# Gate and up of two feed-forward networks as one Strassen step, weight sums on GpSimd, row sums on VectorE

## The chip, the cores and the metric

The kernel runs on one core of one Trainium2 chip. The metric is the device time of one execution in microseconds; before the change three runs took 2273.12, 2274.82 and 2277.91 us, median 2274.82. The arithmetic is fp32 throughout: a product of two fp32 matrices is made of three passes of TensorE over operands that are split into a high part (rounded to the fp32r format) and the low rest.

## The reference

One inference step of a decoder layer for 1056 rows (1024 of a prompt, 32 of eight samples) of 1024 channels:

```python
h = h + 0.5 * swiglu(rmsnorm(h, g_ff1), w1_gate, w1_up, w1_down)
mix = token_mix(rmsnorm(h, g_mix), ...)      # projection, attention, convolution, output projection
h = h + mix
h = h + 0.5 * swiglu(rmsnorm(h, g_ff2), w2_gate, w2_up, w2_down)
gate = sigmoid(rmsnorm(h, g_ple) @ w_pg + b_pg)
h = h + gate * (p @ w_pp)                    # then a last rmsnorm

def swiglu(x, wg, wu, wd):
    return (silu(x @ wg) * (x @ wu)) @ wd
```

The two networks have D_FF = 2816 hidden channels; w_gate and w_up are 1024 x 2816 and w_down is 2816 x 1024. They are the bulk of the arithmetic.

## The kernel before

Channels lie on the 128 partitions, rows along the free dimension. The 1056 rows are three blocks of RB = 352 (`NRB` = 3), the 1024 channels KC = 8 chunks. `h` stays in SBUF. The norm's gain is applied before the split (`gain_high` on ScalarE, `gain_low` on VectorE, into `n_hi` and `n_lo`), its 1/root only behind the matmuls (`rstd`). All engines run their own list of instructions in order, tied by semaphores; nothing is planned at run time, and the order of each list is written by hand.

A feed-forward network is `ffn` with a `body` for each of GROUPS = 11 groups of 256 hidden channels, the middle ones in a loop. Weights come in slots of 128 x 1024 from `wstream` through two buffers `raw`, are rounded by ScalarE (`high`, L941) and split by VectorE (`low`, L1418) into one of six ring places. Per group TensorE makes six hidden tiles (three row blocks, two chunks): `contract` for gate and for up, each 8 chunks x 3 passes of `split_product` (L507 to L509) into two PSUM banks. Then, row block by row block, `down`: 8 output tiles of 2 x 3 matmuls each, through the four PSUM banks 4 to 7 in turn. VectorE scales gate and up by `rstd` (L1481), ScalarE applies silu (L981), VectorE multiplies (L1487), ScalarE rounds (L986) and VectorE splits the hidden tile (L1493); `add_tile` (L1463) adds each down tile into `h`. `down` of one row block stands between the hidden tiles of the next ones, and the last group's `down` stands beside the first row block's next norm (`squares`, `norm_sum`, `norm_root`, `norm_recip`, `norm_scale`, `norm_high`, `norm_low`).

GpSimd does no arithmetic in the networks; elsewhere it squares three tiles (L482) and scales the last rows (L489, L495). The order around the change is set by the in-order queues of PE, ScalarE and VectorE and, for weights, by SP, which loads the next slot when the last split of a buffer is counted.

```python
def split_product(out, w_h, w_l, x_h, x_l, first, last):
    nc.tensor.matmul(out, w_l, x_h, start=first, stop=False)
    nc.tensor.matmul(out, w_h, x_l, start=False, stop=False)
    return nc.tensor.matmul(out, w_h, x_h, start=False, stop=last)
```

Of the kernel before, what the change touches and what calls it, by code (L numbers as in the profile page):

```python
# [30 lines left out]
RAW = 2  # L31
# [9 lines left out]
PLE_RING = {"pp0": 4, "g0": 5, "g1": 0, "g2": 1, "g3": 2, "pp1": 3, "g4": 5, "g5": 0, "g6": 1, "g7": 2}  # L41
N_ALL = N_PLE + len(PLE_ORDER)
FF2_RING = N_FF2 % RING
# [23 lines left out]
T_FF1 = 0  # L67
T_WIN = T_FF1 + 6 * GROUPS
T_FF2 = T_WIN + CC * NRB
T_PLE = T_FF2 + 6 * GROUPS  # L70
# [26 lines left out]
Z_PAIR = 7  # L97

# [37 lines left out]
GLU_TAPS = (0, 0, 0, 3, 4, 2, 0, 4, 4, 2, 2, 3)  # L136
TAPS_AT = 3 * (2, 2, 3, 3, 3, 4, 4, 7) + (2, 2, 3, 3, 3, 3, 0, 0)
# [17 lines left out]
def program(nc, wstream, pairw, wpe_d, wn_d, ukT_d, xT, hist, gains, trig, ident_d, tri_d, smask_d, cache,  # L155
# [18 lines left out]
    ptab = sb(ctx, "ptab", [1, DEC_B * N_PAGES], i32)  # L174
# [33 lines left out]
    gu = sb(za, "gu", [P, 2, 2, RB])  # L208
    sq = sb(za, "sq", [P, KC, RB])
    red = sb(za, "red", [P, RB])  # L210
    rstd = sb(za, "rstd", [P, NRB, RB])
    n32 = sb(za, "n32", [P, KC, RB])
    za.close()
    zb = scope()
# [29 lines left out]
    zn = scope()  # L244
    n_hi = sb(zn, "n_hi", [P, KC, ROWS], f32r)
# [5 lines left out]
    ring = {}  # L251
    raw = [sb(zr, f"raw{i}", [P, 1024]) for i in range(RAW)]
    for i in (2, 3, 0, 1, 4, 5):
        ring[i] = sb(zr, f"whi{i}", [P, 1024], f32r), sb(zr, f"wlo{i}", [P, 1024], f32r)
    whi, wlo = ([ring[i][x] for i in range(RING)] for x in range(2))
    zr.close()
    zy = scope()
    sb(zy, "pad_y1", [P, RAW * 1024 + 8 * 1024])
# [8 lines left out]
    q = sb(zc, "q", [NOPE + ROPE, 2, SEQ])  # L267
    k = sb(zc, "k", [NOPE + ROPE, 2, SEQ])
    pw = [sb(zc, f"pw{i}", [P, PW]) for i in range(2)]
    qn = sb(zc, "qn", [P, PAIRS * NEW])  # L270
    sb(zc, "pad_r1", [P, 6 * 1024 - 4 * SEQ - 2 * PW - PAIRS * NEW])
    V = sb(zc, "V", [P, QB, P])
    pr = sb(zc, "pr", [P, 2, 2, SEQ])
    SS = sb(zc, "SS", [P, PAST + NEW])
# [19 lines left out]
    x_in = [sem(f"x_in{r}") for r in range(1, NRB)]  # L294
# [11 lines left out]
    hid_high, hid_ready = sem("hid_high"), sem("hid_ready")  # L306
    sq_ready, sq_half, sq_summed = sem("sq_ready"), sem("sq_half"), sem("sq_summed")
# [31 lines left out]

    def load_tile(eng, n, pg):  # L340
# [20 lines left out]
    def _(sp):  # L361
# [4 lines left out]
        for r in range(1, NRB):  # L366
            sp.wait_ge(w_split, r)
            sp.dma_start(raw[r - 1][:, :], wstream[r + 1]).then_inc(raw_in[r - 1], 16)
            sp.dma_start(h[:, :, rows(r)], xT[:, :, rows(r)]).then_inc(x_in[r - 1], 16)
# [3 lines left out]
        sp.dma_start(ptab[:, :], ptab_d).then_inc(const_in, 16)  # L373

        with sp.Fori(1, (N_WO - RAW) // RAW) as g:
            for s in range(RAW):
                sp.wait_ge(w_split, RAW * g + s + 1)
                sp.dma_start(raw[s][:, :], wstream[RAW * g + s + RAW]).then_inc(raw_in[s], 16)
# [14 lines left out]
        sp.wait_ge(const_in, 4 * 16)  # L393
# [110 lines left out]
    def _(pe):  # L504
# [1669 lines left out]
```

## Time and profile before

| | |
|---|---|
| median of three runs | 2274.82 us |
| profiled execution, its own time (span, first to last instruction) | 2279.2 us |
| TensorE busy | 2206.4 us, 97% |
| VectorE busy | 1237.1 us, 54% |
| ScalarE busy | 644.5 us, 28% |
| GpSimd busy | 105.7 us, 5% |
| mean granted TensorE clock | 0.985 of 2.4 GHz |

The page gives no time around the span; the span is itself above all three timed runs. Matmuls are pipelined, so that the sum of their records is more than TensorE's busy time; the pace is read from how many start in a stretch. A line number can be that of a helper which many places call.

### The profile page before, as it was taken

The numbers are of one execution on the slowest core, as the hardware profiler recorded it, in microseconds if no ns is written. First come the engines' busy times: TensorE is split into PE (matmuls) and PEld (weight loads), VectorE is DVE, ScalarE is ACT, GpSimd is POOL, SyncE is SP. The second block draws the span as 40 slices with busy tenths as digits, with TensorE's granted clock in tenths as the row PEclk, the third lists the DMA queues.
The fourth block names the chain that finished last, engine by engine and source line by source line (L and its number), as shares of the span: only waits on it lengthen the run. The fifth ranks groups of instructions, "written<-read, shape, count | busy, mean of one in ns | idle before, by whom it ended". The sixth has DMA issues, their size and how long they took to land.

```text
span 2279.2 us, 35787 instructions
## 1 busy us (share of the span) xinstructions
PE 2206.4 (97%) x14180; PEld 2099.6 (92%) x14180; DVE 1237.1 (54%) x1823; ACT 644.5 (28%) x1071; POOL 105.7 (5%) x160
## 2 busy tenths in 40 slices
PE   8999999999999999989989899999999999999995
PEld 8999999999999999866656799999999999999995
DVE  7544444444445766577786655444444444435756
ACT  6111211211212423145556433111121121122524
POOL 0000000000000000012232100000000000000002
PEclk9999999999999999989999999999999999999998
DMA  4111111111111232046455311111111111111202
GB/s 155 56 47 46 37 37 55 55 46 39 44 37 56 77 104 100 24 118 120 127 162 148 124 38 44 50 56 46 46 37 37 55 55 40 43 46 37 84 19 76
DMA packets 62824, 149.39 MB, mean 66 GB/s; under 512 B 12177, under 2 KB 34146, under 8 KB 62482
## 3 DMA queue, kind: packets, MB, share of 16 engines
q1 hardware_dynamic: 53330, 121.13, 17.3%
q0 software_dynamic: 8176, 25.54, 4.0%
q10 hardware_dynamic: 1232, 1.54, 0.2%
q8 instruction: 58, 0.95, 0.2%
q14 instruction: 28, 0.23, 0.0%
HBM read 137.76 MB, written 10.42 MB: 65 GB/s over the span
## 4 chain that ended last, share of the span: by engine, by line
PE 86%; DVE 9%; ACT 4%; issue 1%; DMA 1%; DVEq 0%; POOLq 0%; POOL 0%; SPq 0%; ACTq 0%
PE ps L507 26%; PE ps L509 26%; PE ps L508 26%; PE ps L602 2%; PE ps L684 2%; DVE cacc L1760 1%; DVE stat L1819 1%; PE ps L698 1%; PE ps L709 1%; PE ps L617 1%; ACT pr L1184 1%; DVE rstd L1435 1%; PE ps L525 0%; DVE pr L1832 0%; PE ps L740 0%
## 5 line engine op out<-in xcount | busy, mean ns | idle before, releaser
L507 PE MATMUL ps<-n_hi,wlo 128*128 128x352 f32 x2832 | 924.2, 326 | 16.5 <-DVE n_lo L1456 9.9
L509 PE MATMUL ps<-n_hi,whi 128*128 128x352 f32 x2832 | 914.9, 323 | 0.0
L508 PE MATMUL ps<-n_lo,whi 128*128 128x352 f32 x2832 | 912.8, 322 | 0.0
L507 PEld LDWEIGHTS ps<-n_hi,wlo 128*128 128x128 f32 x2832 | 534.7, 189 | 20.9 <-issue 11.6
L508 PEld LDWEIGHTS ps<-n_lo,whi 128*128 128x128 f32 x2832 | 536.1, 189 | 2.5 <-issue 0.2
L509 PEld LDWEIGHTS ps<-n_hi,whi 128*128 128x128 f32 x2832 | 536.1, 189 | 0.0
L1481 DVE TENSOR_TENSOR gu<-ps,rstd 128x704 f32<-128x704 f32 x132 | 117.6, 891 | 502.3 <-PE ps L509 502.2
L981 ACT ACTIVATE gu<-gu 128x352 f32<-128x352 f32 x132 | 65.7, 498 | 1078.7 <-DVE gu L1481 1078.5
L507 PE MATMUL ps<-hid_hi,wlo 128*128 128x352 f32 x1104 | 358.6, 325 | 2.8 <-DVE h L1463 2.8
L509 PE MATMUL ps<-hid_hi,whi 128*128 128x352 f32 x1104 | 355.9, 322 | 0.0
L508 PE MATMUL ps<-hid_lo,whi 128*128 128x352 f32 x1104 | 355.1, 322 | 0.0
L1463 DVE SCALAR_TENSOR_TENSOR h<-ps,h 128x352 f32<-128x352 f32 x552 | 274.4, 521 | 147.9 <-PE ps L509 146.6
L1418 DVE TENSOR_TENSOR wlo<-raw,whi 128x1024 fp32r<-128x1024 f32 x164 | 201.9, 1243 | 40.6 <-ACT whi L941 40.6
L507 PEld LDWEIGHTS ps<-hid_hi,wlo 128*128 128x128 f32 x1104 | 207.6, 188 | 5.8 <-DVE h L1463 3.4
L508 PEld LDWEIGHTS ps<-hid_lo,whi 128*128 128x128 f32 x1104 | 208.3, 189 | 0.0
L509 PEld LDWEIGHTS ps<-hid_hi,whi 128*128 128x128 f32 x1104 | 208.2, 189 | 0.0
L941 ACT ACTIVATE whi<-raw 128x1024 fp32r<-128x1024 f32 x164 | 167.4, 1046 | 89.3 <-DMA raw<-in_wstream 51.7
L1760 DVE SCALAR_TENSOR_TENSOR cacc<-vext,gain,cacc 128x1024 f32<-128x1024 f32 x96 | 121.7, 1288 | 0.0
L1493 DVE TENSOR_TENSOR hid_lo<-gu,hid_hi 128x352 fp32r<-128x352 f32 x132 | 69.2, 525 | 73.4 <-ACT hid_hi L986 73.4
L1487 DVE TENSOR_TENSOR gu<-gu 128x352 f32<-128x352 f32 x132 | 69.3, 525 | 72.2 <-ACT gu L981 72.2
L986 ACT ACTIVATE hid_hi<-gu 128x352 fp32r<-128x352 f32 x132 | 65.7, 498 | 80.8 <-DVE gu L1487 80.8
L684 PE MATMUL ps<-k,q 96*128 96x512 f32 (+3 forms) x192 | 76.9, 511 | 7.0 <-ACT pr L1184 7.0
(181 smaller groups left out, 1386.3 us busy)
## 6 DMA issues: line engine op xcount, KB each, us to landing
raw<-in_wstream SPq DMA_DIRECT2D x167, 512.0 KB, 3.6
tT<-in_cacheT SPq DMA_DIRECT2D x64, 144.0 KB, 3.2
tT<-in_cacheT POOLq DMA_DIRECT2D x64, 144.0 KB, 3.3
tN<-in_cache SPq DMA_DIRECT2D x64, 128.0 KB, 2.9
tN<-in_cache POOLq DMA_DIRECT2D x64, 128.0 KB, 3.1
hsave<-h POOLq DMA_DIRECT2D x3, 1408.0 KB, 6.7
h<-hsave SPq DMA_DIRECT2D x3, 1408.0 KB, 12.7
h<-in_xT SPq DMA_DIRECT2D x2, 1408.0 KB, 8.9
```

The costliest lines, as they stand in the source:

```text
L507: nc.tensor.matmul(out, w_l, x_h, start=first, stop=False)
L508: nc.tensor.matmul(out, w_h, x_l, start=False, stop=False)
L509: return nc.tensor.matmul(out, w_h, x_h, start=False, stop=last)
L684: nc.tensor.matmul(psf[:, hh * 1024 + c:hh * 1024 + e], q[:, hh, i * P:(i + 1) * P], k[:, hh, c:e], start=True, stop=(e < w))
L941: nc.scalar.activation(whi[ring][:, :], raw[n % RAW][:, :], ACT.Copy).then_inc(w_hi, 1)
L981: nc.scalar.activation(gu[:, t % 2, 0, :], gu[:, t % 2, 0, :], ACT.Silu).then_inc(act_gate, 1)
L1418: nc.vector.tensor_tensor(wlo[ring][:, :], raw[n % RAW][:, :], whi[ring][:, :].bitcast(f32), ALU.subtract)\
L1463: nc.vector.scalar_tensor_tensor(out=h[:, o, rows(r)], in0=ps[:, 4 + y % 4, 0:RB], scalar=factor, in1=h[:, o, rows(r)], op0=ALU.mult, op1= ...
L1481: nc.vector.tensor_tensor(gu[:, t % 2, :, :], ps[:, b:b + 2, 0:RB], rstd[:, t // 2:t // 2 + 1, :].broadcast_to([P, 2, RB]), ALU.mult)\
L1487: nc.vector.tensor_tensor(gu[:, t % 2, 1, :], gu[:, t % 2, 1, :], gu[:, t % 2, 0, :], ALU.mult)\
L1493: nc.vector.tensor_tensor(hid_lo[:, f, rows(r)], gu[:, t % 2, 1, :], hid_hi[:, f, rows(r)].bitcast(f32), ALU.subtract).then_inc(hid_ready, 1)
L1760: last = nc.vector.scalar_tensor_tensor(out=out, in0=src, scalar=w, in1=written[c][1], op0=ALU.mult, op1=ALU.add)
```

## The change

Each network's gate and up are made in units. A unit is one weight matrix's two chunks of 128 hidden channels for all 1056 rows. The weight block (two chunks by two halves of the 1024 channels) is A11, A12, A21, A22; the rows are two pairs (528 rows each) of two sides (264 rows), and the gained rows' channel halves by sides are B11, B21, B12, B22. Seven products of 4 chunks replace eight, in the form with intermediate sums: the sums of A are made by GpSimd for every unit (`weight_sums`), those of B by VectorE once for each network (`operand_sum`: T1 to T4). Seven operands, split into XH and XL for two pairs, take the place of `n_hi` and `n_lo`. Some products add onto a bank which has been copied out meanwhile (`take` on ScalarE, `add_bank` on VectorE), so that a unit waits for these reads; four quarters of the rows (`QUADS`) then pass through scaling, silu, multiplying and splitting. Weight blocks are 128 x 512 in a ring of four. A group is gate, `down` of the group before, up; the first group has no `down` ahead, and the last `down` (`down_last`) stands alone at the end. The next norm follows it. `hsave`, page table and constants are loaded at other places in the queues, and counts of semaphores follow.

The core of the diff (the first `up_steps` is ScalarE's, the second VectorE's; the last list is VectorE's for the first unit of the first network, and the second network has such a list in another order):

```diff
+HALF = RB * NRB // 4
+PAIR_ROWS = 2 * HALF
+KH = KC // 2
+BLK = KH * P
+BLKS = 4
+PRODUCTS = 7
+UNIT_OPERANDS = ("B11", "B21", "T2", "T3", "T1", "T4", "B22")
+UNIT_BANKS = (0, 4, 0, 2, 0, 2, 0)
+UNIT_OPENS = (True, True, False, True, False, False, False)
+FF_UNITS = 2 * GROUPS
+FF_BLOCKS = FF_UNITS * PRODUCTS + 4 * GROUPS
+X_ORDER = ([("B11", 0), ("B21", 0), ("T2", 0), ("T3", 0), ("T1", 0), ("B22", 0), ("T4", 0),
+            ("B11", 1), ("B21", 1), ("T2", 1), ("T3", 1), ("T1", 1), ("T4", 1), ("B22", 1)],
+           [("B11", 0), ("B21", 0), ("B11", 1), ("B21", 1), ("T2", 0), ("T2", 1), ("T3", 0),
+            ("B22", 0), ("T3", 1), ("T1", 0), ("T1", 1), ("T4", 0), ("T4", 1), ("B22", 1)])
+SUM_ORDER = ([("T1", 0), ("T2", 0), ("T3", 0), ("T4", 0), ("T1", 1), ("T2", 1), ("T3", 1), ("T4", 1)],
+             [("T1", 0), ("T3", 0), ("T2", 0), ("T1", 1), ("T2", 1), ("T4", 0), ("T3", 1), ("T4", 1)])
...
+        def weight_sums(a, n, y=None):
+            if y is not None:
+                pool.wait_ge(one_ready, count(a.i, 2 * DOWN, y))
+            elif a.u:
+                pool.wait_ge(prod, count(a.i, 28, PRODUCTS * a.u - 1))
+            if a.u:
+                pool.wait_ge(blk_ready, count(a.i, 36, a.m))
+            pool.wait_ge(raw_in[0], count(a.i, 96, 16 * (n // RAW + 1)))
+            pool.wait_ge(raw_in[1], count(a.i, 96, 16 * (n // RAW + 1)))
+            w = (a.slot + 2) % BLKS
+            nc.gpsimd.tensor_tensor(bsum[w][:, :], A21, A22, ALU.add).then_inc(s_made, 1)
+            pool.wait_ge(s_made, count(a.i, 20, 5 * a.u + 1))
+            nc.gpsimd.tensor_tensor(bsum[w][:, :], bsum[w][:, :], A11, ALU.subtract).then_inc(s_made, 1)
+            pool.wait_ge(s_made, count(a.i, 20, 5 * a.u + 2))
+            nc.gpsimd.tensor_tensor(s4[:, :], A12, bsum[w][:, :], ALU.subtract).then_inc(s_made, 1)
+            if y is None and a.u:
+                pool.wait_ge(prod, count(a.i, 28, PRODUCTS * a.u))
+            nc.gpsimd.tensor_tensor(bsum[(a.slot + 3) % BLKS][:, :], A11, A21, ALU.subtract).then_inc(s_made, 1)
+            pool.wait_ge(prod, count(a.i, 28, PRODUCTS * a.u + 1))
+            nc.gpsimd.tensor_tensor(bsum[(a.slot + 4) % BLKS][:, :], A21, A22, ALU.add).then_inc(s_made, 1)
+        def group_sums(f, i, g, n0, y0):
+            weight_sums(gate_at(f, i, g), gate_raw(n0, g))
+            weight_sums(up_at(f, i, g), gate_raw(n0, g) + 4, y0 + DOWN * g)
...
+            def unit(i, m, u, slot, y=None, entry=False, sums=()):
+                for s, operand in enumerate(UNIT_OPERANDS):
+                    pe.wait_ge(blk_ready, count(i, 36, m + s + 1))
+                    if s == 0 and (i is not None or u):
+                        pe.wait_ge(dve_read, count(i, 16, 4 * u))
+                    if s == 1 and y is not None:
+                        pe.wait_ge(one_free, count(i, 2 * DOWN, 4 + y))
+                    if s in (2, 4, 5):
+                        pe.wait_ge(act_read, count(i, 12, 3 * u + {2: 1, 4: 2, 5: 3}[s]))
+                    if s == 6:
+                        pe.wait_ge(dve_read, count(i, 16, 4 * u + 2))
+                    w = (slot + s) % BLKS
+                    for p in range(2):
+                        if entry:
+                            pe.wait_ge(x_ready, len(X_ORDER[f]) * f + X_ORDER[f].index((operand, p)) + 1)
+                        for c in range(KH):
+                            last = split_product(ps[:, UNIT_BANKS[s] + p, 0:HALF], bhi[w][:, c * P:(c + 1) * P],
+                                                 blo[w][:, c * P:(c + 1) * P], XH[operand, p][:, c, :],
+                                                 XL[operand, p][:, c, :], UNIT_OPENS[s] and c == 0, c == KH - 1,
+                                                 not UNIT_OPENS[s])
+                    last.then_inc(prod, 1)
+                    if s in sums:
+                        pe.wait_ge(dve_read, 4 * u + 1)
+                        norm_sum(norm, sums[s], y0 - NRB + sums[s])
...
+            unit(None, blocks, units, 0, y=y0 - 1 if f else None, entry=True,
+                 sums={1: 0, 2: 1, 3: 2} if f == 0 else {3: 2})
+            unit(None, blocks + 7, units + 1, 3, y=y0)
+            with pe.Fori(0, (GROUPS - 1) // 2) as i:
+                for j in range(2):
+                    m, u, slot, y, g = blocks + 14 + 18 * j, units + 2 + 2 * j, 2 + 2 * j, y0 + DOWN * j, GROUPS * f + j
+                    unit(i, m, u, slot, y=y)
+                    down(i, m + 7, u, slot + 7, y, g)
+                    unit(i, m + 11, u + 1, slot + 11, y=y + DOWN)
+            m = blocks + FF_BLOCKS - 4
+            down_last(m, FF_BLOCKS - 4)
...
+        def take(a, n, b, t, q):
+            consumed(a, n)
+            nc.scalar.activation(quad(t, *q), bank_pair(b), ACT.Copy).then_inc(act_read, 1)
...
+        def up_steps(b, n, after):
+            take(b, 1, 0, U, QUADS[0])
+            sum_high(b, 4)
+            consumed(b, 2)
+            raw_high(b, 5, n + 1, 1)
+            take(b, 3, 0, U, QUADS[2])
+            hid(b, 0)
+            sum_high(b, 6)
+            take(b, 4, 2, U, QUADS[1])
+            raw_high(b, 7, n + 2, 0)
+            consumed(b, 5)
+            if after is not None:
+                raw_high(b, 8, n + 2, 1)
+                hid(b, 1)
+                sum_high(after, 2)
...
+        def sum_low(a, k):
+            ve.wait_ge(s_made, count(a.i, 20, 5 * a.u + {2: 3, 3: 4, 4: 5, 6: 3}[k]))
+            block_low(a, k, s4[:, :] if k == 6 else bsum[(a.slot + k) % BLKS][:, :])
...
+        def add_bank(a, n, b, t, q, taken):
+            consumed(a, n)
+            ve.wait_ge(act_read, count(a.i, 12, 3 * a.u + taken))
+            nc.vector.tensor_tensor(quad(t, *q), quad(t, *q), bank_pair(b), ALU.add).then_inc(dve_read, 1)
...
+        def gate_last(b):
+            consumed(b, 7)
+            ve.wait_ge(g_final, count(b.i, 8, 4 * b.g + 4))
+            nc.vector.tensor_tensor(quad(U, *QUADS[3]), bank_pair(0), quad(G, *QUADS[3]), ALU.mult).then_inc(dve_read, 1)
...
+        def up_steps(b, n, after):
+            add_bank(b, 2, 4, U, QUADS[0], 1)
+            sum_low(b, 4)
+            gate_with(b, 0)
+            raw_low(b, 5, n + 1, 1)
+            sum_low(b, 6)
+            hid_low_part(b, 0)
+            raw_low(b, 7, n + 2, 0)
+            add_bank(b, 5, 0, U, QUADS[1], 3)
+            gate_with(b, 1)
+            if after is not None:
+                raw_low(b, 8, n + 2, 1)
+            else:
+                raw_low(b, 8, n + 3, 0)
+            add_bank(b, 6, 2, U, QUADS[2], 2)
+            gate_with(b, 2)
+            hid_low_part(b, 1)
+            if after is not None:
+                sum_low(after, 2)
...
+            gate_last(t)
+            hid_low_part(t, 2)
+            sum_low(a, 3)
+            hid_low_part(t, 3)
+            add_bank(a, 2, 4, G, QUADS[0], 1)
+            sum_low(a, 4)
+            scale(a, 0)
+            raw_low(a, 5, n + 1, 1)
+            sum_low(a, 6)
+            raw_low(a, 7, n + 2, 0)
+            scale_again(a, 0)
+            add_bank(a, 5, 0, G, QUADS[1], 3)
...
+            raw_low(b, 0, n + 4, 0)
+            adds(i, y, 14, 18)
+            raw_low(b, 1, n + 4, 1)
+            adds(i, y, 18, DOWN)
+            sum_low(b, 2)
+            sum_low(b, 3)
+            up_steps(b, n + 4, after)
...
+        def gate_first_end(f, n0):
+            a, b = gate_at(f, None, 0), up_at(f, None, 0)
+            add_bank(a, 5, 0, G, QUADS[1], 3)
+            sum_low(a, 6)
+            add_bank(a, 6, 2, G, QUADS[2], 2)
+            for r in range(NRB) if f == 0 else (NRB - 1,):
+                norm_recip(2 * f, r)
+            ve.wait_ge(one_free, 4 + (Y_FF1, Y_FF2)[f])
+            for x in range(3):
+                scale(a, x)
+            raw_low(b, 0, n0 + 2, 0)
+            scale_last(a)
+            raw_low(b, 1, n0 + 2, 1)
+            for x in range(4):
+                scale_again(a, x)
+            consumed(a, 7)
...
+        first = gate_at(0, None, 0)
+        raw_low(first, 0, 0, 0)
+        operand_low(0, "B11", 0)
+        operand_low(0, "B21", 0)
+        raw_low(first, 1, 0, 1)
         norm_sum(0, 0, None)
+        operand_sum(0, "T1", 0)
+        operand_sum(0, "T2", 0)
+        operand_low(0, "T2", 0)
+        sum_low(first, 2)
+        operand_sum(0, "T3", 0)
+        operand_low(0, "T3", 0)
+        sum_low(first, 3)
+        operand_low(0, "T1", 0)
+        operand_low(0, "B22", 0)
+        operand_sum(0, "T4", 0)
+        operand_low(0, "T4", 0)
+        operand_low(0, "B11", 1)
+        operand_low(0, "B21", 1)
+        operand_sum(0, "T1", 1)
+        operand_sum(0, "T2", 1)
+        operand_low(0, "T2", 1)
+        add_bank(first, 2, 4, G, QUADS[0], 1)
+        operand_sum(0, "T3", 1)
+        norm_sum(0, 1, Y_NORM1)
+        sum_low(first, 4)
+        operand_low(0, "T3", 1)
+        operand_low(0, "T1", 1)
+        raw_low(first, 5, 1, 1)
+        norm_sum(0, 2, Y_NORM1 + 1)
+        operand_sum(0, "T4", 1)
+        operand_low(0, "T4", 1)
+        operand_low(0, "B22", 1)
```

VectorE's list at the end of the first network, and what it says of the order there (the second network's end is alike, with `gain_low` and `embed_low` in place of `norm_scale` and `norm_low`):

```diff
+        gate_first_end(0, N_FF1)
+        groups(0, N_FF1, Y_FF1)
+        y = Y_FF1 + DOWN * (GROUPS - 1)
+        for o in range(KC):
+            add_down(None, o, 0, y + o)
+        low(N_WIN, 0)
+        low(N_WIN + 1, 1)
+        norm_sum(1, 0, None)
+        for o in range(KC):
+            add_down(None, o, 1, y + KC + o)
+        norm_recip(1, 0)
+        norm_scale(1, 0, y + 2 * KC, G_MIX)
+        for o in range(4):
+            add_down(None, o, 2, y + 2 * KC + 1 + o)
+        norm_low(0)
+        for o in range(4, KC):
+            add_down(None, o, 2, y + 2 * KC + 1 + o)
+        norm_sum(1, 1, y + 2 * KC)
```

## Rows read from the trace of the kernel before

**Rows 1.** The page: busy time, share and instructions; shares of the last chain.
```profile
PE 2206.4 (97%) x14180; PEld 2099.6 (92%) x14180; DVE 1237.1 (54%) x1823; ACT 644.5 (28%) x1071; POOL 105.7 (5%) x160
...
PE 86%; DVE 9%; ACT 4%; issue 1%; DMA 1%; DVEq 0%; POOLq 0%; POOL 0%; SPq 0%; ACTq 0%
```
**Rows 2.** Busy time by stretch: stretch, length, engines, clock, DMA share, GB/s.
```profile
20.60:60.00 39.40, 39.40 (x245) 38.98 (x245) 33.28 (x43) 30.92 (x42) 0.00 (x0) 1.00 0.24 78
...
1410.00:2080.00 670.00, 670.00 (x4198) 668.80 (x4197) 297.70 (x467) 116.02 (x177) 0.00 (x0) 1.00 0.15 46
```
**Rows 3.** Groups by line and form, TensorE: busy us, mean ns, idle before.
```profile
L509 PE MATMUL ps<-n_hi,whi 128*128 128x352 f32 x2832 | 914.9, 323 | 0.0
```
**Rows 4.** The chain that ended last, at its start: start us, us, what.
```profile
9.90 0.63 PE ps L507
```
**Rows 5.** Instructions in order of time, 943.9 to 945.0: start us, us.
```profile
943.52 1.26 DVE L1733 TENSOR_TENSOR qpe<-qpe,cs 128x1056 f32<-128x1056 f32 x1
943.69 1.50 PE L602 MATMUL ps<-cq,wn 128*128 128x32 f32 x12
```
**Rows 6.** Groups by line and form, VectorE.
```profile
L1481 DVE TENSOR_TENSOR gu<-ps,rstd 128x704 f32<-128x704 f32 x132 | 117.6, 891 | 502.3 <-PE ps L509 502.2
...
L1487 DVE TENSOR_TENSOR gu<-gu 128x352 f32<-128x352 f32 x132 | 69.3, 525 | 72.2 <-ACT gu L981 72.2
...
L1435 DVE RECIPROCAL rstd<-rstd 128x352 f32<-128x352 f32 x15 | 35.3, 2352 | 10.8 <-ACT rstd L964 10.8
...
L1426 DVE TENSOR_TENSOR sq<-sq 128x1408 f32<-128x1408 f32 x14 | 22.7, 1622 | 15.2 <-ACT sq L948 15.2
...
L1428 DVE TENSOR_TENSOR sq<-sq 128x704 f32<-128x704 f32 x14 | 12.5, 892 | 0.5
```
**Rows 7.** Groups by line and form, ScalarE.
```profile
L986 ACT ACTIVATE hid_hi<-gu 128x352 fp32r<-128x352 f32 x132 | 65.7, 498 | 80.8 <-DVE gu L1487 80.8
...
L964 ACT ACT_TABLE_LOAD x13 | 16.7, 1283 | 0.2
...
L964 ACT ACTIVATE rstd<-ps,stat 128x352 f32<-128x352 f32 x15 | 8.3, 554 | 17.8 <-PE ps L525 17.7
...
L953 ACT ACTIVATE n_hi<-n 128x2816 fp32r<-128x2816 f32 x3 | 7.7, 2553 | 13.1 <-DVE n L1441 13.1
```
**Rows 8.** Order of time, VectorE, 753 to 768 us.
```profile
764.72 1.81 DVE L1463 SCALAR_TENSOR_TENSOR h<-ps,h 128x352 f32<-128x352 f32 x4
```
**Rows 9.** Line L482 of GpSimd: shortest, median and longest, ns.
```profile
L482 POOL TENSOR_TENSOR lnsq<-cacc x3: 2528/2529/3511, 1257.2 to 1262.2; 128x1408 f32<-128x1408 f32 x3
```
**Rows 10.** Order of time, VectorE and GpSimd near the end.
```profile
2250.57 6.64 POOL L489 TENSOR_TENSOR y_rows<-y_rows,rstd 128x2816 f32<-128x2816 f32 x1 [14.86 <-DVE rstd L1435]
...
2251.19 6.40 DVE L2047 TENSOR_TENSOR sq<-sq 128x352 f32<-128x352 f32 x1
```
**Rows 11.** Order of time, VectorE and GpSimd, 1260 to 1266 us.
```profile
1260.73 6.02 DVE L1418 TENSOR_TENSOR wlo<-raw,whi 128x1024 fp32r<-128x1024 f32 x2
...
1262.16 3.51 POOL L482 TENSOR_TENSOR lnsq<-cacc 128x1408 f32<-128x1408 f32 x1
```
**Rows 12.** Short stretches, TensorE alone: length, busy, granted clock, DMA share, GB/s.
```profile
762.60:765.20 2.60, 0.07 (x1) 1.00 0.00 0
765.60:768.90 3.30, 3.30 (x13) 0.50 0.06 7
...
2242.00:2243.90 1.90, 0.16 (x2) 1.00 0.00 0
2244.40:2247.80 3.40, 3.40 (x22) 1.00 0.00 0
```
**Rows 13.** The chain that ended last, 748 to 766 us.
```profile
749.72 4.05 DVE n L1441 x8
...
758.74 3.09 DVE n_lo L1449
```
**Rows 14.** The page, DMA issues: KB each, median us to landing.
```profile
raw<-in_wstream SPq DMA_DIRECT2D x167, 512.0 KB, 3.6
```

More of the change, by code:

```diff
@@ new lines, in _ @@
+        sum_high(first, 3)
+        operand_high(0, "T3", 0)
+        operand_high(0, "T1", 0)
+        operand_high(0, "B22", 0)
+        operand_high(0, "T4", 0)
+        squares(0, 0, x0_in[KC // 2 - 1], 16)
+        for c in range(KC):
+            act.wait_ge(x1_in[c // KH], 16)
+            b_chunk(1, G_FF1, c)
+            if c == KH - 1:
+                operand_high(0, "B11", 1)
+        operand_high(0, "B21", 1)
+        operand_high(0, "T2", 1)
+        take(first, 1, 0, G, QUADS[0])
@@ new lines, in _ @@
+        squares(0, 1, x1_in[1], 16)
+        sum_high(first, 4)
+        operand_high(0, "T3", 1)
+        operand_high(0, "T1", 1)
+        consumed(first, 2)
+        raw_high(first, 5, 1, 1)
+        squares(0, 2, x1_in[1], 16)
+        take(first, 3, 0, G, QUADS[2])
+        take(first, 4, 2, G, QUADS[1])
+        act.wait_ge(one_ready, Y_FF1)
+        operand_high(0, "T4", 1)
+        operand_high(0, "B22", 1)
+        sum_high(first, 6)
+        for r in range(NRB):
+            norm_root(r, Y_NORM1 + r)
@@ new lines, in _ @@
+        operand_high(1, "B21", 1)
+        sum_high(first, 2)
+        operand_high(1, "T2", 0)
+        operand_high(1, "T2", 1)
+        sum_high(first, 3)
+        operand_high(1, "T3", 0)
+        take(first, 1, 0, G, QUADS[0])
+        squares(2, 2, one_free, 4 + wo_y((7, 2)) + 1)
+        operand_high(1, "B22", 0)
+        operand_high(1, "T3", 1)
+        sum_high(first, 4)
+        take(first, 3, 0, G, QUADS[2])
+        operand_high(1, "T1", 0)
+        operand_high(1, "T1", 1)
+        consumed(first, 2)
@@ new lines, in add_down, with adds @@
+        def add_down(i, o, r, y):
+            ve.wait_ge(one_ready, count(i, 2 * DOWN, y + 1))
+            nc.vector.scalar_tensor_tensor(out=h[:, o, rows(r)], in0=ps[:, 4 + y % 4, 0:RB], scalar=0.5,
+                                           in1=h[:, o, rows(r)], op0=ALU.mult, op1=ALU.add).then_inc(one_free, 1)
+        def adds(i, y0, lo, hi):
+            for x in range(lo, hi):
+                half, rest = divmod(x, DOWN // 2)
+                add_down(i, 4 * half + rest % 4, rest // 4, y0 + x)
@@ L1688, in _ @@
         norm_low(2)
[L1689 to L1690 removed]
+        take(2, 1)
+        take(3, 1)
+        ve.wait_ge(n_ready, NRB * KC)
+        take(4, 1)
+        take(5, 1)
         lat_sum(0)
```

864 lines of the change are left out of this document (503 added, 361 removed).

## The prediction

> **What bounds the kernel now.** I read the page first, then the stretches of the two feed-forward networks, then TensorE's groups, then the few places where TensorE stands still. TensorE is busy for 97% of the span and carries 86% of the chain that ended last; VectorE has 54%, ScalarE 28%, GpSimd 5% [rows 1]. In the second network's steady part TensorE is busy for all of 670 us with 4198 matmuls, so one every 159.6 ns, while VectorE works 298 us of it [rows 2]. A matmul's record is 323 ns long [rows 3], so it ends 0.16 us after the next has started. The first network starts at 9.9 us and then runs without a gap [rows 2, 4]. So only two things count here: how long TensorE's columns take, and every stretch in which TensorE waits and did not before.
>
> **Fewer columns.** Gate and up were 2 x 2 x 8 x 3 x 3 = 288 matmuls of 352 columns per group of 256 hidden channels, 6336 for the 22 groups of both networks. A unit is now 7 products x 2 row pairs x 4 chunks x 3 passes = 168 matmuls of 264 columns; 44 units are 7392. At the higher clock 352 columns stream in 146.7 ns, so a matmul costs 12.9 ns beside them. No row has 264 columns of this kind. I carry the 12.9 ns over: 110.0 + 12.9 = 122.9 ns. The ends: 111 ns, the pace of 32-column matmuls which each load 128 columns of weights (twelve in 1.50 us, the last one's record counting some 0.28, [rows 5]), and 159.6 if fewer columns gained nothing. Proportion would give 119.7. I take 122.9, nearest to the same instruction: 1011.2 - 908.5 us, **-103 us**. A product (24 matmuls) is 2.95 us, a unit 20.6.
>
> The Trainium skill (TensorE: Matmul & The Clock Gate, Back-to-back issue gap) has N/2.4 + 2.5 ns for matmuls in a row. It gives 149 ns for 352 columns, where the row shows 159.6, and 112.5 for 264; by that the term would be -180 and the result a rival below.
>
> **Prices of the rest.** VectorE: 528 columns, between 352 (0.525) and 704 (0.891), are 0.71 us; 512 are 0.69; 1056 are 1.26 [rows 5, 6]. Queued behind each other they take 0.07 to 0.08 less (four of 0.52 in 1.81, [rows 8]). ScalarE, between 0.498 for 352 and 2.553 for 2816 [rows 7]: 512 are 0.63, 528 0.65, 1056 1.09. GpSimd, 512 columns with two inputs: 0.92 by the squares of 1408 columns in 2.53 [rows 9], 1.21 by the product of 2816 in 6.64 [rows 10]; the latter has two different inputs as here, the former the denser access. I take 1.1 and keep both.
>
> **Work per group beside TensorE.** VectorE has 18 block splits, 24 adds of `down` and 22 operations on quarters: 18 x 0.62 + 24 x 0.45 + 22 x 0.63 = 36 us, of 64 us that TensorE needs (2 x 20.6 + 144 x 0.1596). ScalarE has some 20, GpSimd 11. Nobody is full; removed work off TensorE's path (wide scaling, whole-block splits) gains nothing. Weights are asked for many microseconds ahead of use and land in 3.6 us [rows 14]. So the costs are latencies, at places where TensorE's next instruction waits for somebody's queue.
>
> **Up to gate, once per group.** Gate's first product reopens bank 0, which `gate_last` of the unit before reads; TensorE waits for it. In VectorE's queue `gate_last` stands behind `sum_low(after, 2)`, which waits for three dependent GpSimd sums that may begin only when six of the seven products are consumed. And VectorE and GpSimd exclude each other when VectorE reads two SBUF inputs: an addition of 352 columns issued beside GpSimd's 6.64 us operation took 6.40 us instead of 0.53 [rows 10], and splits of 1.24 us took 6.02 for two, in turn with GpSimd's operations [rows 11]. From the end of product six: sum 1 to 1.2; `gate_with` to 1.75; sum 2 to 2.85; `hid_low_part` to 3.4; sum 3 to 4.5; sum 4 is already queued and goes ahead, to 5.6; `sum_low` to 6.2; `gate_last` (one input in PSUM) to 6.85. TensorE could have begun at 2.95 - 0.16 = 2.8. It waits 4.1 us. Low end: sums of 0.92 and no exclusion, 0.1 + 2.8 + 0.7 + 0.7 + hops = 4.5, a wait of 1.7; high end, sums of 1.21, 4.6. There are 10 such places in each network: 20 x 4.1 = **+82** (34 to 92). Between gate and up lies `down`, 23 us, which covers gate's chain; its four spare banks cover the first adds.
>
> The Trainium skill (GPSIMD Engine Reference, Elementwise — side-by-side cycle accounting) gives 4497 ns for an addition of 2048 columns; a quarter, an estimate of 1.12 us, would leave the wait at 4.2.
>
> **Inside the up unit.** Its sums may start only when `down` has ended. ScalarE's `take` of bank 0 stands behind `sum_high(b, 3)`, which needs sum 4: with 0.1 us between dependent sums that is at 4.9, the copy to 5.6, `take` to 6.3. TensorE wants bank 0 again at 5.9. 0.5 us (0 to 0.9) x 20 = **+10**.
>
> **The clock.** After the 2.6 us in which TensorE stood still at 762 us, the granted clock is 0.50, the 1.2 GHz level, for the next 3.3 us; after 1.9 us at 2242 it stays at 2.4 GHz [rows 12]. A wait of 4 us should do what the 2.6 us did: half of some 3.4 us, 1.7 lost, 20 times: **+34** (0 to 34).
>
> **First network's entry.** All seven operands of both row pairs have to exist within the first unit, split and summed on VectorE, in one order: pair 1 only after pair 0 is complete, and the squares' sums between. VectorE's queue up to the first block of the second unit: 22 operations of 1056 columns x 1.18 = 26; 8 blocks x 0.62 = 5; 3 row sums of 2.9 [rows 6] = 9; 6 quarters, 4; 3 reciprocals of 2.35, 7; 51 us. It begins in earnest at about 11 us (block, four chunks, B11 on ScalarE after the first transfers). Waits for ScalarE's half of a split come on top, some 13 us (1.1 for each sum that is made, rounded and split, the squares, both B of pair 1). The second unit so starts at 74 us, not at 9.9 + 20.6 = 30.5: **+44** (31 without the waits). Before, TensorE ran through this stretch with VectorE at 33 of 39 us [rows 2].
>
> **Second network's entry.** After the last output-projection tile VectorE has 20 x 1.18 + 6 x 0.62 + 2.9 + 6 x 0.63 + 2.35 = 36 us, and some 6 of waits, ahead of the second unit; TensorE has 20.6 of work: **+22** (16 to 26). Before there was no gap.
>
> **Exits.** The last `down` has nothing beside it. In the first network rows 0 are added 10.6 us after the last product; squares 2.55, sums 2.9 to 16; adds of rows 1 stand behind, TensorE out of banks meanwhile; then table 1.28 and root 0.55 [rows 7], reciprocal 2.35, scaling 4.05, rounding 2.55, split 3.09 [rows 6, 7, 13]: projection starts at 35 where TensorE's own work ends at 23, 12 lost; before 2.6 + 1.7 were lost here [rows 12]. **+8.** In the second network rows 2's adds stand behind the gain (4.05), the reciprocal and the embedding: 33 against 23, before nothing: **+10.** Together 18 (8 to 22).
>
> **Sum.** -103 + 82 + 10 + 34 + 44 + 22 + 18 = +107 us. The profiled execution's own span is 2279.2 us, 4.4 above the median of the three times (2274.8); 0.2% of difference between executions. On the median: **2382 us**, slower by 4.7%.
>
> **Rivals.** *The handover stays short* (17%): the three sums are ready before product seven ends, so that TensorE waits only for `gate_last` itself, 0.9 us, the clock stays up and the up unit doesn't wait; with columns at proportion. 2275 + 107 - (126 - 18) - 24 = 2250, faster. It decides from a handover below about 1 us in all, clock included. For it: GpSimd has long stretches idle and its operations may be shorter than the long ones in the trace. Against: rows 10 and 11. *Columns at the pace of the weight load* (18%): 111 to 112.5 ns, 77 to 88 us better: about 2300, still slower. For it: that pace is shown [rows 5]; against: 159.6 for 352 columns has 10 ns more than one would then expect. *Matmuls do not get shorter* (3%): 7392 x 159.6, 271 us more, 2653. Forecast 57%. The rest, 5%, lies about the time before.
>
> A measurement of this kernel can tell 0.2% from no change. Faster 0.20 (the first rival and its meeting with the second), same 0.03, slower 0.77. The forecast's own range is 2310 to 2430: entries and exits at their low ends and the clock staying up give some 2310, longer sums 2420. With the rivals the range is 2250 to 2430.
>
> **What would show it.** The pace of the 264-column matmuls (122.9 against 111); one gap per group ahead of gate's first product, released by `gate_last`, with a half-clock stretch behind it; GpSimd's 512-column sums near 1.1 us, and VectorE's two-input operations stretched beside them; the second unit's start near 74 us. Gaps below 1 us, or a second unit near 45 us, would make it wrong.

## The result: 2432.6 us, slower by 6.9%

The changed kernel took 2432.55 us (median; 2431.06 to 2433.62), the kernel before 2275.9 on the same chips: ratio 1.0685, interval 1.067 to 1.070. The forecast was 2382, with a range to 2430. The direction was right and every wait stood where it was forecast, but nearly all were longer, and the time lies outside the range. The profiled spans are 2430.8 and 2279.2 us, a difference of 151.6, which is taken apart below; it is 5 us less than that of the medians, since the kernel before was profiled in an execution that took longer than all its timed ones. (In the diff above, the unchanged line `norm_sum(0, 0, None)` is printed too early; it stands behind `operand_low(0, "T4", 0)`.)

The page of the kernel after, to set beside [rows 1]; the last line is the instruction queue q8: packets, MB, share. In the kernel before it had 58 packets:

```profile
PE 2162.6 (89%) x15236; PEld 2046.0 (84%) x15236; DVE 1536.8 (63%) x2171; ACT 819.7 (34%) x1382; POOL 414.7 (17%) x380
...
PE 69%; DVE 12%; POOL 7%; ACT 5%; issue 4%; DMA 1%; POOLq 0%; DVEq 0%; SPq 0%; ACTq 0%
...
q8 instruction: 141, 2.31, 0.4%
```

TensorE has 1056 matmuls more and is busy 44 us less, but its share of the chain falls from 86% to 69%. Its waits, by what ended them (total us, times, longest):

```profile
PE ps L703 <- DVE U L1898: 91.7, 20, 5.1
PE ps L703 <- DVE xl_B L1844: 45.3, 3, 25.7
PE ps L703 <- ACT U L1229: 19.2, 20, 1.0
PE ps L703 <- DVE G L1881: 13.3, 2, 7.9
...
PE ps L703 <- DVE h L1909: 9.5, 4, 3.3
```

A handover is the step from an up unit's last product to the next gate's first. Of the lines above, the first is `gate_last`, once per handover; the third is `take` within the up unit; the second and fourth are the entries; the last the exits. One handover of the second network, TensorE alone (stretch, length, busy, granted clock, DMA share, GB/s):

```profile
1809.95:1814.65 4.70, 0.26 (x3) 0.77 0.01 3
1814.70:1819.20 4.50, 4.45 (x20) 0.50 0.36 113
1819.60:1837.10 17.50, 17.50 (x146) 1.00 0.10 31
1837.30:1859.90 22.60, 22.60 (x144) 1.00 0.15 48
```

TensorE stands 4.7 us, then makes 20 matmuls in 4.5 us at the 1.2 GHz level (225 ns each), then, at the higher clock, one of 264 columns every 121 ns (17.5 us for 144 whole ones of the 146 counted), then `down` at its old pace. The chain of waits through that handover (start us, us, what):

```profile
1807.64 1.28 POOL bsum L612
...
1809.00 1.62 POOL bsum L614
...
1810.70 1.62 POOL s L616
...
1812.44 0.07 DVE blo L1854
...
1813.12 0.89 issue
1814.01 0.70 DVE U L1898
...
1814.75 0.59 PE ps L703
```

and VectorE, with GpSimd's sum 4, in order of time beside it:

```profile
1807.44 0.70 DVE L1868 TENSOR_TENSOR U<-U,ps 128x528 f32<-128x528 f32 x1 [0.84 <-PE ps L705]
1808.17 1.32 DVE L1892 TENSOR_TENSOR U<-U,G 128x528 f32<-128x528 f32 x1
1809.41 1.78 DVE L1903 TENSOR_TENSOR L<-U,H 128x528 fp32r<-128x528 f32 x1
1812.28 1.26 POOL L619 TENSOR_TENSOR bsum<-raw 128x512 f32<-128x512 f32 x1
1812.44 1.65 DVE L1854 TENSOR_TENSOR blo<-bsum,bhi 128x512 fp32r<-128x512 f32 x1 [1.24 <-POOL s L616]
1814.01 0.69 DVE L1898 TENSOR_TENSOR U<-ps,G 128x528 f32<-128x528 f32 x1
...
1815.39 0.69 DVE L1854 TENSOR_TENSOR blo<-bsum,bhi 128x512 fp32r<-128x512 f32 x1
```

The order is the forecast one: three sums, `sum_low(after, 2)`, `gate_last`, TensorE. The sums take 1.28 us, and 1.62 with an operation of VectorE before them; VectorE's operations on two SBUF inputs take 1.32 to 1.78 beside them, and the split 0.69 alone (1815.39). The ends show that the two engines take turns, as forecast: `gate_with` ends 0.57 us after sum 1, `hid_low_part` 0.57 after sum 2, the split 0.55 after sum 4, which went ahead of it and took no longer than alone (1.26). At the 20 handovers `gate_with` has records of 1.07 to 1.40 us, by when it was issued, and always ends 0.56 to 0.57 behind sum 1. With one input in PSUM nothing waits (1807.44, 0.70). In the up unit (the chain at 1860 us) `take` stands behind sum 4, as forecast:

```profile
1861.99 1.28 POOL bsum L614
...
1863.45 1.15 issue
1864.61 1.30 POOL bsum L619
...
1866.47 0.60 ACT U L1229
```

### The profile page after: what moved, and what is told of

Same layout as the page of the kernel before. It is cut to its first block, busy times and chain, and to the rows that moved or that the text cites. A ratio compares the mean times of both kernels' runs of the same rounds, so it can differ in the third digit from the quotient of the medians.

```text
span 2430.8 us, 40235 instructions
## 1 busy us (share of the span) xinstructions
PE 2162.6 (89%) x15236; PEld 2046.0 (84%) x15236; DVE 1536.8 (63%) x2171; ACT 819.7 (34%) x1382; POOL 414.7 (17%) x380
## 4 chain that ended last, share of the span: by engine, by line
PE 69%; DVE 12%; POOL 7%; ACT 5%; issue 4%; DMA 1%; POOLq 0%; DVEq 0%; SPq 0%; ACTq 0%
PE ps L703 21%; PE ps L704 21%; PE ps L705 21%; POOL bsum L614 2%; POOL bsum L612 2%; PE ps L823 2%; DVE cacc L2209 2%; POOL s L616 2%; DVE stat L2268 1%; POOL bsum L619 1%; DVE rstd L1784 1%; PE ps L905 1%; ACT sq L1169 1%; DVE xf_T L1835 1%; DVE U L1898 1%
## 5 line engine op out<-in xcount | busy, mean ns | idle before, releaser
L703 PE MATMUL ps<-xh_B,blo 128*128 128x264 f32 x1056 | 327.0, 310 | 150.3 <-DVE U L1898 91.7
L703 PE MATMUL ps<-xh_T,blo 128*128 128x264 f32 x1408 | 404.6, 287 | 24.3 <-ACT U L1229 19.2
L704 PE MATMUL ps<-xl_T,bhi 128*128 128x264 f32 x1408 | 401.5, 285 | 0.0
L705 PE MATMUL ps<-xh_T,bhi 128*128 128x264 f32 x1408 | 400.9, 285 | 0.0
L703 PE MATMUL ps<-H,blo 128*128 128x352 f32 x1056 | 346.3, 328 | 17.2 <-DVE h L1909 9.2
L705 PE MATMUL ps<-H,bhi 128*128 128x352 f32 x1056 | 343.3, 325 | 0.0
L704 PE MATMUL ps<-L,bhi 128*128 128x352 f32 x1056 | 343.2, 325 | 0.0
L703 PE MATMUL ps<-n_hi,wlo 128*128 128x352 f32 x720 | 240.9, 335 | 9.3 <-DVE n_lo L2393 3.8
L705 PE MATMUL ps<-n_hi,whi 128*128 128x352 f32 x720 | 234.9, 326 | 0.0
L704 PE MATMUL ps<-n_lo,whi 128*128 128x352 f32 x720 | 234.2, 325 | 0.0
```

The lines of the kernel that those rows point to most:

```text
L703: nc.tensor.matmul(out, w_l, x_h, start=first, stop=False, skip_group_check=onto)
L704: nc.tensor.matmul(out, w_h, x_l, start=False, stop=False, skip_group_check=onto)
```

## Experiments

Theory: the time is in waits that queue order and GpSimd's sums make, with the half clock behind them. Rival: the sums themselves are late, so a wait that is removed comes back at a later product. All times stand beside medians of the kernel before of 2271 to 2275 us, so that times of different experiments compare to some 4 us.

**1. `gate_last` first** (VectorE).

```diff
             hid_low_part(b, 1)
-            if after is not None:
-                sum_low(after, 2)
-            else:
+            if after is None:
                 raw_low(b, 9, n + 2, 1)
...
             gate_last(t)
+            sum_low(a, 2)
             hid_low_part(t, 2)
```

> VectorE's gate_last goes ahead of sum_low(after, 2) in its queue; nothing else changes. Theory (the queue order makes the wait): TensorE's wait ahead of gate's first product falls from 4.7 us to about 1.1 (the 0.3 of the last product and 0.7 of gate_last), the half-clock stretch behind it goes (2.05 us each), 20 times: 2433 - 20 x (3.6 + 2.05) = 2320 us. Rival (the weight sums themselves are late, and the order only says where one waits): gate's third product waits for sum 2's block instead, and at most the 5.8 us of two products are hidden once; the gain stays below half, 2375 us or more.

Measured 2343.7 us (ratio 1.0319, 1.0302 to 1.0336). Sixteen waits fell to at most 1.9 us, but four kept 4.4 to 5.1, all in the first network, at every second handover; the view puts three of them down to the first weight block:

```profile
PE ps L703 <- DVE U L1898: 26.1, 16, 1.9
...
PE ps L703 <- DVE blo L1854: 13.8, 4, 4.4
```

The queue order made most of the wait. The 24 us short of the expectation are more than covered by 0.7 us more at each of the sixteen (the two operations ahead of `gate_last` still wait their turn behind sums 1 and 2) and by the four long ones, which no theory had.

**2. `take` first** (ScalarE).

```diff
-            take(b, 1, 0, U, QUADS[0])
             sum_high(b, 4)
...
             sum_high(b, 2)
+            take(b, 1, 0, U, QUADS[0])
             sum_high(b, 3)
```

> ScalarE copies bank 0 of the up unit's first product out (take) ahead of sum_high(b, 3), not behind it. Theory (take stands behind a wait for GpSimd's fourth sum): the 1.17 us wait ahead of up's third product goes, 20 to 22 times: 2433 - 24 = 2409 us. Rival (the third product waits for its own weight block, made from sum 2): no change, 2433.

Measured 2420.1 (1.0654, 1.0637 to 1.0672), half of the gain. `take` was last, and the block made of sum 2 is next: where ScalarE's `take` stood, VectorE's split now ends 21 waits.

```profile
PE ps L703 <- DVE blo L1855: 9.6, 21, 1.0
```

**3. Exchanged banks** (up units use 0 for 2 and 2 for 0; ScalarE and VectorE read the banks from the same table).

```diff
-UNIT_BANKS = (0, 4, 0, 2, 0, 2, 0)
+UNIT_BANKS = ((0, 4, 0, 2, 0, 2, 0), (2, 4, 2, 0, 2, 0, 2))
...
                     if s == 0 and (i is not None or u):
+                        pe.wait_ge(dve_read, count(i, 16, 4 * u - 1))
+                    if s == 3 and (i is not None or u):
                         pe.wait_ge(dve_read, count(i, 16, 4 * u))
```

> Up units use banks 0 and 2 the other way round, so that the next unit's first product opens a bank that was read earlier; its fourth product waits for gate_last instead. VectorE's order is that of the changed kernel, with gate_last behind sum_low. Theory: no wait ahead of gate's first product (4.7) and no half clock (2.05), 20 times, and none ahead of the second unit of either network (8.0 and 5.6, half clock 2.5 and 2.2): 2433 - 135 - 18 = 2280 us. Rival (sums late): a wait of several us shows ahead of gate's third product, 2375 us or more.

Measured 2325.9 (1.0242, 1.0225 to 1.0259). No wait stands at gate's third product, so the rival falls. At the handovers within a turn of TensorE's loop the wait is gone; at the turn, after every second group, 4.8 to 5.1 us from start to start stay in the first network and 1.6 to 2.0 in the second:

```profile
PE ps L703 <- DVE U L1900: 18.8, 4, 4.8
...
PE ps L703 <- issue: 8.4, 7, 1.8
```

The view names `gate_last` for the four, but it is no longer waited for there; it only ends at the same moment. The second units start only 0.7 us sooner: their raw blocks are split behind the reciprocals.

**4. The wait filled.**

```diff
+                    if s == 0 and i is not None and u % 2 == 0:
+                        for x in range(35):
+                            nc.tensor.matmul(ps[:, 4, 0:HALF], bhi[slot % BLKS][:, 0:P], XH["B11", 0][:, 0, :], start=True, stop=True)
                     if s == 0 and (i is not None or u):
                         pe.wait_ge(dve_read, count(i, 16, 4 * u))
```

> 35 matmuls of 264 columns into a bank that is free (4.2 us, results not used) are put on TensorE ahead of the wait for gate_last, in all groups of the two loops. Theory: the wait stays as long (4.7 us from the last product to gate's first), the clock stays at its higher level behind it: 2433 - 20 x 2.05 = 2392 us. Rival (the clock's fall is not from the standing still, or costs nothing since GpSimd is late next): 2433 us or a little more.

Measured 2434.1 (1.0715, 1.0697 to 1.0733): no gain, as the rival had it, but not for the rival's reason: at the ordinary handovers the clock stayed up (number 10 has the price), and at the loop's turns the filling itself came late. The chain at one turn of the second network, where L737 is the filling:

```profile
1661.27 1.32 issue
1662.59 0.50 PE ps L737 x2
1663.09 2.59 issue
1665.68 2.36 PE ps L737 x10
```

No semaphore stands between two of these matmuls, and TensorE still stands 2.6 us: its instructions are not there. This pointed to number 6.

**5. Short sums.** Here and in number 8 part of the arithmetic is left out, as the expectations say.

```diff
-            nc.gpsimd.tensor_tensor(bsum[w][:, :], A21, A22, ALU.add).then_inc(s_made, 1)
+            nc.gpsimd.tensor_tensor(bsum[w][:, 0:64], A21[:, 0:64], A22[:, 0:64], ALU.add).then_inc(s_made, 1)
```

> The changed kernel with GpSimd's five sums of a unit on 64 columns, not 512; ScalarE and VectorE round and split a raw block in their place, so that all other instructions and waits stay (the sums of the weights are left out). Theory (three sums of 1.29 to 1.62 us and VectorE stretched beside them are the handover): the wait ahead of gate falls from 4.7 to about 1 us, the half clock goes, the wait in the up unit goes, the entries lose what VectorE was stretched (2.8 and 5 us): 16 handovers of 5.7, 20 of 1.1 and 8 for the entries make 2433 - 122 = 2311 us; at TensorE's loop turns in the first network some 4.8 us stay, as after the earlier queue order. Rival (the queue hops and product six's end set it, the sums' length is covered): a wait of 3 us or more stays, 2390 us or more.

Measured 2304.0 (1.0146, 1.0129 to 1.0163). Waits on `gate_last` are some 1.1 us from start to start, those on `take` are gone, and the second units start 4.1 and 4.9 us sooner after the entries began; the four long waits at every second handover of the first network stay and read "issue" now. So the length of GpSimd's sums beyond 64 columns, with VectorE's waits for its turn, costs some 126 to 129 us of the 157.

```profile
PE ps L709 <- issue: 21.5, 8, 4.7
PE ps L709 <- DVE U L1904: 16.6, 16, 1.8
```

One sum of 64 columns, and one of 512 (changed kernel), groups by form:

```profile
L614 POOL TENSOR_TENSOR bsum<-raw 128x64 f32<-128x64 f32 x44 | 15.1, 343 | 1153.9 <-PE ps L711 1143.5 <-DMA raw<-in_wstream 10.3
```
```profile
L612 POOL TENSOR_TENSOR bsum<-raw 128x512 f32<-128x512 f32 x44 | 56.9, 1294 | 1189.4 <-PE ps L705 1178.3 <-DMA raw<-in_wstream 11.1
...
L616 POOL TENSOR_TENSOR s<-raw,bsum 128x512 f32<-128x512 f32 x44 | 64.9, 1475 | 3.4
```

Between the two sizes lie 2.12 ns a column, which leaves 0.21 us that do not depend on the columns.

**6. Exchanged banks, TensorE's loops written out.**

```diff
-            with pe.Fori(0, (GROUPS - 1) // 2) as i:
+            for i in range((GROUPS - 1) // 2):
```

> The kernel with exchanged banks, and TensorE's five-turn loops of both networks written out; the other engines' loops stay. Theory (TensorE's loop of two groups is fetched anew at each turn, 16 KB packets of its instruction queue come in every turn, and TensorE waits for them): the waits of 4.8 to 5.1 us at four turns of the first network and of 1.6 to 2.0 at four of the second go, with the half clock behind the long ones: 2326 - 4 x (4.9 + 1) - 4 x 1.7 = 2296 us. Rival (the turn of another engine's loop, or gate_last, is what TensorE waits for there): 2326 us, the waits stay.

Measured 2295.6 (1.0098, 1.0081 to 1.0115). No handover waits any more, with VectorE's and ScalarE's loops and `gate_last` where they were; the rival is out. The page's line of q8, and of TensorE's waits the longest in the networks' steady part:

```profile
q8 instruction: 121, 1.98, 0.3%
```
```profile
PE ps L703 <- ACT U L1231: 21.1, 20, 1.1
```

Writing out TensorE's loops alone takes 20 packets from q8, so q8 is read as TensorE's queue. In the trace its 16 KB packets come through both looped networks of the changed kernel, some ten a turn of 144 us, three of them within 11 us of the turn; in the kernel before none comes between 148 and 716 us. The loop there held one group (432 matmuls), this one two (960), since the ring of four blocks repeats after two. Numbers 4 and 6 together show that TensorE waits at the turn for its own instructions; that the long loop is fetched anew is read from the packets, and the packets alone do not make a wait: in number 6 they come all the way too, every 11 to 22 us, and nothing waits for them. Why a turn costs 4.8 us in one network and 1.7 in the other is open, as is the length from which it happens.

**7. All repairs.** Number 6 with `take` first, and at the entries (VectorE's list; in ScalarE's the sums' blocks go ahead of silu):

```diff
             add_bank(a, 6, 2, G, QUADS[2], 2)
+            raw_low(b, 0, n0 + 2, 0)
+            raw_low(b, 1, n0 + 2, 1)
             for r in range(NRB) if f == 0 else (NRB - 1,):
                 norm_recip(2 * f, r)
+                if r < NRB - 1:
+                    continue
+                sum_low(b, 2)
             ve.wait_ge(one_free, 4 + (Y_FF1, Y_FF2)[f])
+            scale_last(a)
             for x in range(3):
                 scale(a, x)
-            raw_low(b, 0, n0 + 2, 0)
-            scale_last(a)
-            raw_low(b, 1, n0 + 2, 1)
+            sum_low(b, 3)
```

> Exchanged banks, TensorE's loops written out, take ahead of sum_high(b, 3), and at both entries the second unit's raw blocks and its sum 2 split ahead of the gate's reciprocals and scaling. If the terms add up: 2296 less 20 x 0.54 for take and some 15 for the two entries (waits of 7.4 and 5.0 us and their half clock): 2270 us. If the entries' waits only move to a later product (bank 0, which waits for the scaling): 2285 us.

Measured 2271.1 (0.9992, 0.9982 to 1.0001): the terms add up, and the kernel stands where the one before stood. The entries' rival is in part right: in the first network the entry's wait moved to product two of the second unit, whose banks wait for the reciprocals:

```profile
PE ps L703 <- DVE rstd L1787: 8.4, 4, 4.6
```

**8. One pair's operands.**

```diff
+            k = 8 if p else HALF
-            nc.vector.tensor_tensor(out[:, :, :], a, c, op).then_inc(t_made, 1)
+            nc.vector.tensor_tensor(out[:, :, 0:k], a[:, :, 0:k], c[:, :, 0:k], op).then_inc(t_made, 1)
```

> The changed kernel, where the operands of row pair 1 are made on 8 columns of each side only, and TensorE uses those of pair 0 for both pairs (half of the entry's operand work is left out, the row sums and the rest stay). Theory (VectorE's and ScalarE's serial making of operands sets when the second unit starts): the first network's second unit starts about 21 us earlier than 79.3, near 58; the second network's entry some 12 us shorter; 2433 - 33 = 2400 us. Rival (squares, row sums, root and reciprocals set it): the second unit starts after 72 us, 2420 us or more.

Measured 2418.1 (1.0643, 1.0625 to 1.0661): 14 us instead of 33. The first network's second unit starts at 75.2 instead of 79.3, where the theory had 58 and the rival a start after 72; the second network's entry is 6.9 us shorter, not 12. Three stretches of that entry (length; busy of PE, PEld, VectorE, ScalarE, GpSimd; clock, DMA share, GB/s):

```profile
12.20:38.90 26.70, 2.98 (x12) 2.67 (x12) 19.67 (x18) 13.51 (x22) 6.38 (x4) 0.63 0.30 105
40.50:67.00 26.50, 23.23 (x156) 21.92 (x156) 12.53 (x19) 14.14 (x19) 3.67 (x3) 0.89 0.06 21
67.00:75.20 8.20, 0.34 (x3) 0.14 (x3) 8.17 (x9) 1.97 (x4) 2.68 (x3) 0.71 0.00 0
```

TensorE makes 12 matmuls in the first 27 us, while pair 0's seven operands are made; then its unit, then 8 us of reciprocals and scaling. So VectorE's list is not the one bound: a chain nearly as long runs through the order of the operands, TensorE's unit and the reciprocals, and leaving one pair's operands out does not shorten it.

**9. The entry's order.** Number 7 with the second network's order in the first (cut from VectorE's list, against number 7; the lines taken out come later; ScalarE alike):

```diff
-                 sums={1: 0, 2: 1, 3: 2} if f == 0 else {3: 2})
+                 sums={2: 0, 3: 1, 4: 2} if f == 0 else {3: 2})
...
         operand_sum(0, "T1", 0)
-        operand_sum(0, "T2", 0)
-        operand_low(0, "T2", 0)
-        sum_low(first, 2)
         operand_sum(0, "T3", 0)
-        operand_low(0, "T3", 0)
-        sum_low(first, 3)
-        operand_low(0, "T1", 0)
-        operand_low(0, "B22", 0)
-        operand_sum(0, "T4", 0)
-        operand_low(0, "T4", 0)
+        operand_sum(0, "T2", 0)
         norm_sum(0, 0, None)
         operand_low(0, "B11", 1)
         operand_low(0, "B21", 1)
```

> The kernel with all repairs, and the first network's operands made in the second network's order: row pair 1's B11 and B21 ahead of pair 0's low parts of T, the row sums one product later. Theory (at the first entry TensorE's product 1 stands 25.7 us for pair 1, since pair 0's seven operands go first; the lists of VectorE and ScalarE have some 5 us of idle that this order closes): that wait falls to about 14 us, the second unit starts some 5 us earlier, 2271 - 5 = 2266 us. Rival (VectorE's list is full, and only the place of the wait changes): 2271 us, the second unit's start where it was.

Measured 2264.6 (0.9958, 0.9944 to 0.9971): the wait for pair 1 is 11.9 us from start to start, the second unit starts 4.9 us sooner than in number 7, and this version is 6.9% below the changed kernel and 0.4% below the kernel before. The 0.4% is small but clear: the longest of its six times is 2269.1, the shortest of the eleven of the kernel before beside them 2270.7.

```profile
PE ps L700 <- DVE xl_B L1844: 31.4, 3, 12.1
```

**10 and 11. Filled wait without turns, and its control.** The diffs of 4 and 6 on the changed kernel, and that of 6 alone.

> The changed kernel with TensorE's loops written out and with the 35 filling matmuls (4.2 us, results not used) ahead of each wait for gate_last: the filled wait without the loop's turns. Theory (the half clock behind a wait of 4.7 us costs 2.05 us each, 20 times): 41 us less than the unrolled kernel without filling, about 2390 us. Rival (the half clock costs nothing in the sum): no less than it, 2430 us.

> The changed kernel, with TensorE's two loops written out and nothing else. Theory (in the changed kernel the fetching at TensorE's loop turns lies beside the wait for gate_last, and only 0.4 us more than that wait at four turns shows): 2433 - 2 = 2431 us. Rival (the turns cost the same 30 us as in the kernel with exchanged banks): 2403 us.

Measured 2387.2 (1.0482, 1.0459 to 1.0504) and 2433.0 (1.0695, 1.0680 to 1.0711). The filling saves 46 us, 40 of them in the stretches where the handovers lie (697.1 and 697.0 us against 716.9 and 716.8 from the second unit's end to the last product); that is what the half clock costs. In the changed kernel itself the turns are hidden, since TensorE waits for `gate_last` there anyway. In number 11 that wait is as it was:

```profile
PE ps L703 <- DVE U L1898: 91.6, 20, 4.6
```

## Why the prediction was wrong

| term | forecast (ends) | measured | from |
|---|---|---|---|
| columns | -103 | -115 | 7392 at 121.2 ns, not 122.9 |
| up to gate | +82 (34 to 92) | +95 | 20 gaps between matmul starts, 97.3 us, less 0.12 each |
| in the up unit | +10 (0 to 18) | +22 | 20 gaps, 24.8 us, less 0.12 each |
| clock | +34 (0 to 34) | +41 | 20 x 2.05 us, 4.5 us at 220 to 225 ns a matmul for 121 (40 by kernels 10 and 11) |
| entries | +66 (47 to 70) | +83 | below |
| exits | +18 (8 to 22) | +23 | 6 and 17, below; 2 of 151.6 are left |

No wait was overlooked. Two steps failed: the price of GpSimd's sums, and the entries' bound, taken to be VectorE's list. All other terms at their high ends, with the columns as forecast, make no more than 2408 us, and all but the first exit missed in the same direction.

**Columns**: right, and 12 us better; the 12.9 ns beside the columns are 11. The second rival, 111 ns, is out. By the Trainium skill (TensorE: Matmul & The Clock Gate, Back-to-back issue gap) an estimate would have been 112.5 ns, by a formula that, as the section says, leaves the weight loads out; each matmul here has its own, and the trace, at 121, does not agree.

**The waits**: both were there, at the place and for the reason that was forecast, and both were above their high ends. The first step that failed is GpSimd's price: "1.1 us" with 1.21 as the high end. It was scaled down from operations of 1408 and 2816 columns in proportion; 512 columns take 1.29 alone, 0.21 of which do not scale. The estimate of 1.12 us from the Trainium skill (GPSIMD Engine Reference, Elementwise — side-by-side cycle accounting), a quarter of its 2048 columns, has the same fault. In the up unit this is nearly the whole miss: sum 4 ended 5.6 us after `down`, not 4.9. At the handover the order of events was the forecast one, exclusion included; from sum 1's start to the split's end it took 6.45 us instead of 6.1, `gate_last` ended 7.2 us after product six instead of 6.85, and TensorE, whose products are shorter, could have begun at 2.6, not 2.8.

**The clock**: TensorE works 4.5 us at the lower level, not 3.4.

**The entries**: the first network's second unit started at 79.3, not 74, and the second network's 49.8 us after its first, not 42.6:

```profile
11.80:79.20 67.40, 27.75 (x174) 26.09 (x174) 53.87 (x48) 38.88 (x46) 13.10 (x9) 0.94 0.15 50
79.20:102.30 23.10, 23.02 (x168) 23.05 (x168) 13.32 (x20) 7.60 (x13) 3.53 (x3) 0.87 0.15 47
...
1450.60:1500.30 49.70, 27.68 (x172) 26.06 (x170) 44.74 (x39) 26.90 (x33) 15.10 (x9) 0.78 0.07 22
```

The start of 79.3 is 49 us behind 9.9 + 20.4, and the second unit itself takes 2.7 us more than 20.4, since it begins at half clock, 52 in all; in the second network 29 and 2. This is the second step that failed. The forecast let VectorE's list, with its waits for ScalarE, set the start; with one pair's operands left out the start moves by 4.1 us, not 21 (number 8), so that 74 came near in part by luck. Three things were left out: GpSimd's first sums, for which VectorE waits or takes turns (number 5 takes away 4.1 and 4.9 us), the half clock in the second unit (2.7 and 2), and the order of the operands as a bound of its own (number 9: 4.9 us).

**The exits** lie at the forecast places, `add_down` and the next norm. Counted over the same matmuls in both traces, with 23.0 us for the last `down`, the first costs some 6 us (forecast 8) and the second some 17 (forecast 10; 13 to 18 in the other kernels with the same exits). No run tried them alone, so what makes the second longer is not shown.

The rival "handover stays short" fell with GpSimd's price. Number 5 shows that even it would have been slower than before: with waits of 1.1 us and the clock up at most handovers the time is 2304 us, not 2250, since the entries and exits cost more than in its sum, the columns gave 12 us less than its proportion, and the turns of TensorE's loop come to light.

## What to carry over

A saving in columns, here 5 us of every 69 us group, is eaten by one wait of that length per group: before trading matmuls for sums on a slower engine, write down for each bank which engine reads it last and what stands ahead of that read in its queue; here another bank for every second unit took the wait away. Price a short operation from a short one, with its fixed part, not by proportion from a long one. When a loop's body grows, look at the instruction queue's packets: if they start to flow in the steady part, look for a wait at the turn, and try the loop written out (a shorter body was not tried).

## What was not expected of the hardware

TensorE's loop of 960 matmuls costs 4.8 us a turn in the first network and 1.6 to 2.0 in the second when nothing else waits there, and nothing when it is written out (kernels 3 and 6: 30 us). GpSimd and VectorE take turns down to operations this short, and a record contains the wait for the turn: an addition of 512 columns on GpSimd goes from 1.29 to 1.62 us, a split on VectorE from 0.69 to 1.65, while VectorE's operations with one input in PSUM stay at 0.70. So a long record there is to be read by its end, 0.55 to 0.57 us behind the other engine's, not by its length.
